# First mixer of a two-layer trunk on eight cores: another order of its branches, unpadded keys, scores by 64-row matmuls

## The chip, the cores and the metric

The kernel runs as one program on 8 cores of one Trainium2 chip. Each core has its own engines: TensorE (PE) for matmuls, VectorE (DVE), ScalarE (ACT), GpSimd (POOL) and SyncE (SP). ACT, POOL and SP also issue DMA transfers, each in the order of its own instructions. The metric is the device time in microseconds of the slowest core. The eight cores share the work by four sequences and two halves of each.

## The reference, cut to what matters

Two layers act on a residual stream x of 1024 columns. The change lies in the first mixer, of the even layer, which joins an attention branch and a gated branch:

```python
# even layer: x += W_o_ab @ concat(A(h), B(h)),  h = RMSNorm(x),  h @ w_in_ab -> [qA | kA | vA | uB | vB]
q, k, v, zu, zv = split(h @ w_in_ab, [512, 640, 768, 1280])
q = _rms(q.reshape(bn, L, 8, 64), q_norm)          # 8 query heads of 64
k = _rms(k.reshape(bn, L, 2, 64), k_norm)          # 2 key heads (groups), each for 4 query heads
# A: a block of 128 queries reads the keys of its own block and of the one before (window 128)
s = einsum('...qhgd,...khd->...hgqk', q, k) * ATTN_SCALE + bias
p = softmax(concatenate([s, sink]))[..., :-1]
o = einsum('...hgqk,...khd->...qhgd', p, v)
# B: u * (W_s v + b), W_s a causal 128 x 128 matrix per channel group, v normed, in chunks of 128
# odd layer: x += W_o_c @ (RMSNorm_head(HGRN2(q, f, i)) * sigmoid(g))
# each layer: x += SwiGLU(RMSNorm(x))
```

Prompts are 4 sequences of 4096 positions; 128 samples take one further step each.

## The kernel before

A core holds 18 blocks of 128 positions, two of them in front of its own 16, and 16 samples. Four stages take blocks 0 to 4, 5 to 9, 10 to 13 with the samples, and 14 to 17 through both layers; each streams the weights again. In block 0 only keys and values are computed.

Nothing of the order of instructions is written by hand. `plan` names the steps of each stage (`P.step` with the engines that may run it, `fetch` for a weight tile of 512 KB), and `Planner.schedule` then places them: it simulates the five engines with costs from `Meter`, takes the step that is due first among those that are ready, and so fixes each engine's list before the program is built. A changed price or a changed order of the steps in `plan` therefore moves instructions far away, too. Two stages overlap: while one is in its feed-forward, the next one's mixer is spread between its matmuls.

The steps of the first mixer (`l0`): `norm` (scale, transpose on PE at L646, `h_t`), then `qk` for each block: `kv` (L669, 8 matmuls of 256 columns) and `q` (L669, 8 of 512), squares on ACT, `qk_sum` on DVE, an inverse root `qkr` on POOL, `kn` and `qn` on DVE, `kg` on DVE or POOL, the transposes `qk_t` (L711, five of 128 columns: four of queries and one of keys), and copies out of PSUM. Of keys there are two copies `kc`, into a tile `kT` of 256 columns: group 0 goes to rows 0 to 63 of its left half, group 1 to rows 64 to 127 of its right half, and the rest holds zeros, filled once by `fill_k` into the six slots of the pool pK. `qc` copies 512 columns of queries. `u` (L681 or L669) makes the other half of the gated branch with ACT's `ug` behind it. Then follows for each block `gate_v`: `g` (L669), the activation `gl` on ACT, norm statistics on DVE and `gr` on POOL, `xh`, `mix` (L738, eight matmuls with 64 stationary columns), `t1`, and the product `gm`; and `attn`: four scores `s` (L747, two groups by two key blocks `kb`), `exp_s` on ACT, `p` on DVE (times a table of exponentials of the bias), `pv` (L757), `den`, `rec`, `ot` on DVE, the transposes `o_t` (L766) and a copy `ao`. `out_proj` (L669, `op`) ends it.

The tables of the bias are exponentials that ACT makes itself, `exp_tab` after a load by `load_tb` on SP; the sums of the spatial matrix come from PE (`ws_sums`, L1006) after `load_ws`. `first_fetches` names the seven weight tiles of the mixer (kv, q0, q1, u0, u1, g0, g1), fetched by POOL (L1928) in this order; a tile's slot is free for the next fetch when the last step that reads it has run. Copies out of PSUM run through one helper (L1015).

The samples of the third stage have state updates later on (`new_s`, L991), matmuls with a contraction of 16 rows.

## Time and profile before

| | us |
|---|---|
| time, median of 3 | 1624.31 (1621.37 to 1626.4) |
| the profiled execution's own time | 1623.95 |
| its span on the slowest core | 1622.4 |
| the eight cores' spans | 1614.7 to 1622.4 |
| PE busy | 1577.0 (97%) |
| DVE, ACT, POOL busy | 967.9, 659.7, 420.5 |

The span is the time from the first to the last instruction of a core. Busy times are those of instructions at work; a row of PE's timeline merges neighbouring matmuls of one line and shape, and its duration runs to the end of the last, which overlaps the start of the next row by some 0.17 us. Bracketed times at a row's end are idle time ahead of it and what ended that. The granted clock is a share of full speed, and of the two levels, 1.2 and 2.4 GHz, 1.00 is the higher.

### The profile page before, as it was taken

What the parts mean: (1) busy time and instruction counts of PE and PEld (TensorE: products, weight loads), DVE (VectorE), ACT (ScalarE), POOL (GpSimd) and SP (SyncE); (2) the same over time, 40 slices, a digit from 0 to 9 for tenths busy, and PEclk for the clock granted to TensorE, in tenths of its full rate; (3) what the DMA queues carried; (4) which work ended last, traced back from release to release, by engine and by line L of the source; (5) the groups of instructions that cost most, each with busy time, mean ns of one, the idle gap of its engine ahead of it and who ended that gap; (6) DMA issues with size and microseconds to landing.
All of it is one profiled execution on the core that took longest, in us unless ns stands there. A gap on an engine that the chain in (4) does not pass through costs nothing.

```text
span 1622.4 us, 34514 instructions; the slowest of 8 cores (1614.7 to 1622.4 us)
## 1 busy us (share of the span) xinstructions
PE 1577.0 (97%) x11831; PEld 973.2 (60%) x11831; DVE 967.9 (60%) x2103; ACT 659.7 (41%) x1484; POOL 420.5 (26%) x744
## 2 busy tenths in 40 slices
PE   6889999999999999999999999999999999999998
PEld 3444445766666766566565666675664577675443
DVE  6765645765556876664545655466655577765533
ACT  3834324544326653252322523364443375443400
POOL 5352122112222223341312312222213221222110
PEclk9999999999999999999999999999999999999999
DMA  9777799978959989979699798889586577566951
GB/s 198 161 116 128 144 166 189 165 118 145 182 113 200 177 158 189 168 198 232 199 200 211 149 198 173 203 162 203 139 182 143 167 207 190 174 180 229 284 210 75
DMA packets 79866, 284.91 MB, mean 176 GB/s; under 512 B 9056, under 2 KB 10752, under 8 KB 79664
## 3 DMA queue, kind: packets, MB, share of 16 engines
q0 software_dynamic: 56112, 202.92, 65.3%
q1 hardware_dynamic: 17152, 61.90, 11.5%
q10 hardware_dynamic: 6432, 17.88, 2.9%
q8 instruction: 99, 1.62, 0.4%
q14 instruction: 71, 0.58, 0.1%
HBM read 373.84 MB, written 50.36 MB: 261 GB/s over the span
## 4 chain that ended last, share of the span: by engine, by line
PE 91%; DMA 2%; issue 2%; POOL 2%; DVE 2%; ACT 1%; SPq 0%; ACTq 0%; DVEq 0%; POOLq 0%
PE bank L681 46%; PE bank L669 30%; PE bank L908 6%; DMA X<-xin 2%; PE bank L646 2%; POOL st L1846 1%; PE bank L747 1%; DMA wt<-wall 1%; PE bank L981 1%; PE bank L757 1%; PE bank L906 1%; PE bank L675 0%; PE bank L961 0%; PE bank L888 0%; PE bank L927 0%
## 5 line engine op out<-in xcount | busy, mean ns | idle before, releaser
L681 PE MATMUL bank<-hT,wt 128*128 128x320 bf16 (+3 forms) x5184 | 822.7, 314 | 1.9 <-ACT p L1167 0.6
L681 PEld LDWEIGHTS bank<-hT,wt 128*128 128x128 bf16 x5184 | 497.3, 98 | 266.1 <-issue 9.6
L669 PE MATMUL bank<-wt,af 128*128 128x512 bf16 x1452 | 328.2, 380 | 1.5 <-DVE af L1544 0.9
L1928 POOL DMA_DIRECT2D wt<-wall x269 | 154.4, 576 | 550.2 <-PE bank L681 330.0
L1184 ACT ACTIVATE ft<-bank 128x320 f32<-128x320 f32 (+3 forms) x264 | 122.4, 465 | 373.9 <-PE bank L681 365.0
L1532 DVE SCALAR_TENSOR_TENSOR ft<-ft,bank 128x320 f32<-128x320 f32 (+3 forms) x264 | 137.1, 521 | 190.5 <-ACT ft L1184 189.6
L669 PEld LDWEIGHTS bank<-wt,af 128*128 128x128 bf16 x1452 | 139.7, 98 | 160.0 <-issue 5.3
L1544 DVE TENSOR_TENSOR af<-ft,bank 128x320 bf16<-128x320 f32 (+3 forms) x264 | 137.6, 522 | 59.0 <-PE bank L681 40.8
L1526 DVE SCALAR_TENSOR_TENSOR X<-bank,X 128x512 f32<-128x512 f32 (+1 forms) x140 | 92.9, 665 | 132.6 <-PE bank L669 132.2
L1926 POOL DMA_DIRECT2D wt<-wsc x124 | 70.0, 566 | 268.5 <-PE bank L681 162.2
L1846 POOL TENSOR_TENSOR st<-st,mhalf 128x1 f32<-128x1 f32 (+5 forms) x153 | 130.1, 850 | 22.8 <-DVE qkd L1794 0.2
L1129 ACT ACTIVATE hb<-X 128x1024 bf16<-128x1024 f32 (+1 forms) x72 | 73.3, 1018 | 142.3 <-DVE X L1517 53.2
L908 PE MATMUL bank<-wt,hT 128*128 128x256 bf16 x1056 | 125.6, 273 | 0.7 <-DVE hT L1335 0.5
L669 PE MATMUL bank<-wt,aTm 128*128 128x512 bf16 x528 | 121.7, 379 | 0.2 <-issue 0.2
L908 PEld LDWEIGHTS bank<-wt,hT 128*128 128x128 bf16 x1056 | 102.1, 98 | 17.9 <-issue 1.6
L1843 POOL TENSOR_SCALAR st<-st 128x1 f32<-128x1 f32 (+5 forms) x153 | 36.3, 237 | 283.8 <-ACT hb L1129 147.2
L669 PE MATMUL bank<-wt,hT 128*128 128x512 bf16 (+3 forms) x440 | 86.2, 351 | 2.5 <-DVE hT L1335 1.3
L1335 DVE TENSOR_TENSOR hT<-bank,par_sb 128x1024 bf16<-128x1024 bf16 x68 | 81.2, 1216 | 8.1 <-PE bank L646 7.4
L669 PEld LDWEIGHTS bank<-wt,aTm 128*128 128x128 bf16 x528 | 51.2, 98 | 56.8 <-issue 0.3
L1517 DVE TENSOR_TENSOR X<-bank,X 128x512 f32<-128x512 f32 (+1 forms) x70 | 46.6, 667 | 49.0 <-PE bank L669 49.0
L669 PEld LDWEIGHTS bank<-wt,hT 128*128 128x128 bf16 (+1 forms) x440 | 42.9, 100 | 37.2 <-issue 4.7
L1019 ACT ACTIVATE hb<-X,st 128x1024 bf16<-128x1024 f32 (+1 forms) x41 | 45.5, 1116 | 33.4 <-POOL st L1846 27.5
(207 smaller groups left out, 1442.8 us busy)
## 6 DMA issues: line engine op xcount, KB each, us to landing
wt<-wall POOLq DMA_DIRECT2D x249, 512.0 KB, 10.3
wt<-wsc POOLq DMA_DIRECT2D x112, 512.0 KB, 6.8
wsc<-wt SPq DMA_DIRECT2D x52, 512.0 KB, 9.7
X<-sin SPq DMA_DIRECT2D x32, 512.0 KB, 8.4
X<-xin SPq DMA_DIRECT2D x18, 512.0 KB, 10.4
y<-X ACTq DMA_DIRECT2D x16, 512.0 KB, 10.1
sts<-X ACTq DMA_DIRECT2D x16, 512.0 KB, 6.0
wt<-wall POOLq DMA_DIRECT2D x20, 384.0 KB, 9.0
```

The costliest lines, as they stand in the source:

```text
L669: i = self.e.matmul(out, lhsT=src(k)[:, st.sl(blk)], rhs=wsel(k), start=(k == 0), stop=(k == nk - 1))
L681: i = self.e.matmul(out, lhsT=w.ap[:, w0 + k * 128:w0 + k * 128 + 128], rhs=h[:, k, lo:lo + n], start=(k == 0), stop=(k == 7))
L908: r = self.e.matmul(b.ap[:, i * 256:(i + 1) * 256], lhsT=h[:, k, st.sl(blk)], rhs=w.ap[:, k * 256:(k + 1) * 256], start=(k == 0), stop=(k ...
L1129: self.e.activation(out=hb.ap[:, 0:c], in_=x.ap[:, 0:c], func=AF.Square, scale=1.0 / 32.0, accum_out=s.ap[:, 0:1]).then_inc(*self.up("sums ...
L1184: self.e.activation(out=t.ap[:, 0:n], in_=b.ap[:, 0:n], func=AF.Tanh, scale=0.5).then_inc(*self.up("tg", st.i, l, j, ti))
L1335: self.e.tensor_tensor(out=self.K.hT[st.par][:, :, st.sl(blk)], in0=b.bf[:, 0:1024].rearrange("p (k n) -> p k n", k=8), in1=gain.unsqueeze ...
L1526: self.e.scalar_tensor_tensor(out=xs, in0=b.ap[:, 0:wd], scalar=0.5, in1=xs, op0=ALU.mult, op1=ALU.add).then_inc(*self.up("rd", l, kg, hal ...
L1532: self.e.scalar_tensor_tensor(out=t.ap[:, 0:n], in0=t.ap[:, 0:n], scalar=1.0, in1=b.ap[:, 0:n], op0=ALU.add, op1=ALU.mult).then_inc(*self. ...
L1544: self.e.tensor_tensor(out=a.ap[:, lo:lo + n], in0=t.ap[:, 0:n], in1=b.ap[:, 0:n], op=ALU.mult).then_inc(*self.up("ac", st.i, l, j, ti))
L1846: self.e.tensor_tensor(out=t.ap[0:rw, o:o + n], in0=t.ap[0:rw, i:i + n], in1=self.K.mhalf[0:rw, 0:n], op=ALU.pow).then_inc(*self.up(*done))
L1926: self.e.dma_start(out=b.ap[:, 0:cols], in_=K.wsc[K.WIDX[name]][:, 0:cols]).then_inc(*self.land(b, "w", name, si))
L1928: self.e.dma_start(out=b.ap[:, 0:cols], in_=K.wall[K.WIDX[name]][:, 0:cols]).then_inc(*self.land(b, "w", name, si))
```

## The change

There are three parts. In `l0` the gate branch of all blocks stands first, then the other half `u`, then keys and queries of all blocks, then attention; the weights of the first stage are fetched in that order (g0, g1, u0, u1, kv, q0, q1), and the loads of the spatial matrix and of the bias tables wait for other arrivals. Keys and queries leave PSUM in one copy `kq` of 640 columns (128 of keys alone in block 0), whose columns 512 to 640 hold both groups' keys, one in rows 0 to 63, the other in rows 64 to 127; the padded tiles, their pool and the fills are gone, and pool p12 has 15 tiles, not 13. A score contracts the 64 rows of its group, and in `attn` the two groups of a key block stand next to each other. Besides, the price of a matmul in `Meter` has its factor of 1.5 for all contractions under 64 rows, where it had it for those between 16 and 128.

```diff
--- before.py
+++ after.py
...
@@ -82,7 +82,7 @@
                 mv, lt = k["rhs"], k["lhsT"]
                 n = mv.free_size() if callable(mv.free_size) else mv.free_size
                 kk = lt.partition_size()
-            n *= 1.5 if 16 < kk < 128 and n > 128 else 1
+            n *= 1.5 if kk < 64 and n > 128 else 1
             if name != "transpose" and lt.shape[-1] == 32 and n >= 128:
                 n *= 0.25
             return max(n / 2400.0 * (4 if mv.dtype == F32 and name != "transpose" else 1) + 0.0025, 0.027)
@@ -702,7 +702,7 @@
 
     def qk_t(self, st, blk):
         t, full = self.tile("qn", blk), blk in st.body
-        b = self.take("bank", ("qkT", blk), [("qc", blk) if full else ("kc", 1, blk)])
+        b = self.take("bank", ("qkT", blk), [("kq", blk)])
         self.wait_clear(b)
         self.wait_ge(*self.at("kg", blk))
         if full:
@@ -739,12 +739,14 @@
         i.then_inc(*self.up("mix", blk))
 
     def s(self, blk, g, kb):
-        kk, q = self.tile("kT", blk - 1 + kb), self.tile("qT", blk)
+
+
+        kk, q, gs = self.tile("kq", blk - 1 + kb), self.tile("kq", blk), slice(64 * g, 64 * g + 64)
         b = self.take("bank", ("s", blk, g, kb), [("e", blk, g, kb)])
         self.wait_clear(b)
-        self.wait_ge(*self.at("kc", g, blk - 1 + kb))
-        self.wait_ge(*self.at("qc", blk))
-        self.e.matmul(b.ap, lhsT=kk.ap[:, g * 128:(g + 1) * 128], rhs=q.ap[:, 0:512], start=True, stop=True).then_inc(*self.up("s", blk, g, kb))
+        self.wait_ge(*self.at("kq", blk - 1 + kb))
+        self.wait_ge(*self.at("kq", blk))
+        self.e.matmul(b.ap, lhsT=kk.ap[gs, 512:640], rhs=q.ap[gs, 0:512], start=True, stop=True).then_inc(*self.up("s", blk, g, kb))
 
     def pv(self, blk, g):
         p, v = [self.tile("PT", blk, g, kb) for kb in range(2)], [self.tile("V", blk - 1 + kb) for kb in range(2)]
@@ -1035,23 +1037,14 @@
         self.wait_ge(*self.at("vones"))
         self.copy(v.ap.rearrange("p (g d) -> p g d", g=2)[:, :, 0:64], b.ap[:, 128:256].rearrange("p (g d) -> p g d", g=2)).then_inc(*self.up("v", blk))
 
-    def kc(self, st, g, blk):
-        b = self.tile("qkT", blk)
-        if g == 0:
-            kk = self.take("pK", ("kT", blk), [("s", blk, x, 1) for x in range(2) if blk in st.body] + [("s", blk + 1, x, 0) for x in range(2) if blk != LAST])
-            self.wait_clear(kk)
-            self.wait_ge(*self.at("qkT", blk))
-            self.wait_ge(*self.at("kzero"))
-        else:
-            kk = self.tile("kT", blk)
-            self.wait_ge(*self.at("kc", 0, blk))
-        self.copy(kk.ap[g * 64:g * 64 + 64, g * 128:g * 128 + 128], b.bf[g * 64:g * 64 + 64, 512:640]).then_inc(*self.up("kc", g, blk))
-
-    def qc(self, blk):
-        b, q = self.tile("qkT", blk), self.take("p12", ("qT", blk), [("s", blk, g, kb) for g in range(2) for kb in range(2)])
-        self.wait_clear(q)
-        self.wait_ge(*self.at("kc", 1, blk))
-        self.copy(q.ap[:, 0:512], b.bf[:, 0:512]).then_inc(*self.up("qc", blk))
+    def kq(self, st, blk):
+
+        c0 = 0 if blk in st.body else 512
+        b, kq = self.tile("qkT", blk), self.take("p12", ("kq", blk), [("s", blk, g, kb) for g in range(2) for kb in range(2) if c0 == 0]
+                                                 + [("s", blk + 1, g, 0) for g in range(2) if blk != LAST])
+        self.wait_clear(kq)
+        self.wait_ge(*self.at("qkT", blk))
+        self.copy(kq.ap[:, c0:640], b.bf[:, c0:640]).then_inc(*self.up("kq", blk))
 
     def ao(self, st, blk):
         b = self.tile("oT", blk)
@@ -1735,11 +1728,6 @@
         if i == 5:
             r.then_inc(*self.up("vones"))
 
-    def fill_k(self, i):
-        r = self.e.memset(self.K.pK[:, i, :], 0.0)
-        if i == 5:
-            r.then_inc(*self.up("kzero"))
-
     def ones(self):
         self.e.memset(self.K.onesB[:], 1.0).then_inc(*self.up("ones"))
 
@@ -1948,13 +1936,13 @@
     def load_tb(self, kb):
         x = self.take("X", ("tb", kb), [("Tb", kb)])
         self.wait_clear(x)
-        self.wait_ge(*self.at("w", "u1", 0))
+        self.wait_ge(*self.at("w", "kv", 0))
         self.e.dma_start(out=x.ap, in_=self.K.tb_d[kb]).then_inc(*self.land(x, "tb", kb))
 
     def load_ws(self):
         x = self.take("X", ("ws",), [("WsT",)])
         self.wait_clear(x)
-        self.wait_ge(*self.at("w", "u0", 0))
+        self.wait_ge(*self.at("X", 1))
         self.e.dma_start(out=x.ap, in_=self.K.wsT_d.rearrange("p g t -> p (g t)")).then_inc(*self.land(x, "ws"))
 
     def load_bs(self):
@@ -2060,9 +2048,9 @@
     def first_fetches(st):
         tl = tiles(0, st.width)
         return dict(
-            kv=[("kv", b) for b in st.allb], q0=[("q", b) for b in st.body], q1=[("q", b) for b in st.body],
+            g0=[("g", b) for b in st.body], g1=[("g", b) for b in st.body],
             u0=[("u", st.i, ti, c) for ti in range(len(tl)) for c in (0, 1)], u1=[("u", st.i, ti, c) for ti in range(len(tl)) for c in (2, 3)],
-            g0=[("g", b) for b in st.body], g1=[("g", b) for b in st.body])
+            kv=[("kv", b) for b in st.allb], q0=[("q", b) for b in st.body], q1=[("q", b) for b in st.body])
 
     def qk(st, blk):
         full = blk in st.body
@@ -2088,10 +2076,7 @@
             put(Scalar.put_nv, nbytes=65536, given=("nv_out",))
         P.step("act dve", Either.v, st, blk)
         P.step("pe", Tensor.qk_t, st, blk)
-        for g in range(2):
-            P.step("act dve", Either.kc, st, g, blk)
-        if full:
-            P.step("act dve", Either.qc, blk)
+        P.step("act dve", Either.kq, st, blk)
 
     def attn_s(st):
         P.step("dve", Vector.k_s)
@@ -2140,9 +2125,10 @@
         P.step("dve pool", VectorOrGpsimd.gm, st, blk, uparts)
 
     def attn(st, blk):
-        for g in range(2):
-            for kb in range(2):
+        for kb in range(2):
+            for g in range(2):
                 P.step("pe", Tensor.s, blk, g, kb)
+            for g in range(2):
                 P.step("act", Scalar.exp_s, blk, g, kb)
                 P.step("dve", Vector.p, blk, g, kb)
         for g in range(2):
@@ -2162,14 +2148,15 @@
             fetch("kall", st, [("sS",)])
             fetch("vall", st, [("pvS",)])
         norm(st, st.allb, 0)
-        for blk in st.allb:
-            qk(st, blk)
+        for blk in st.body:
+            gate_v(st, blk)
         for ti, (lo, n) in enumerate(tiles(0, st.width)):
             for c in range(4):
                 P.step("pe", Tensor.u, st, ti, lo, n, c)
                 P.step("act", Scalar.ug, st, ti, lo, n, c)
+        for blk in st.allb:
+            qk(st, blk)
         for blk in st.body:
-            gate_v(st, blk)
             if blk != SB:
                 attn(st, blk)
         out_proj(st, 0)
@@ -2351,7 +2338,6 @@
     P.step("dve", Vector.fills)
     for i in range(6):
         P.step("dve", Vector.fill_v, i, after=[])
-        P.step("dve", Vector.fill_k, i)
     P.at(0, 0)
     A, B, C, Dd = STAGES
     for i, b in enumerate(A.kv):
@@ -2361,7 +2347,7 @@
     for i, (x, ends) in enumerate(first_fetches(A).items()):
         if held(x, 1) == 0:
             ends = ends + first_fetches(B)[x]
-        fetch(x, A, ends, prio=-2.5 + 0.02 * i if i < 3 else -0.06 + 0.03 * i, after=("X", 1) if x == "kv" else None)
+        fetch(x, A, ends, prio=-2.5 + 0.02 * i if i < 3 else -0.06 + 0.03 * i, after=("X", 1) if x == "g0" else None)
     P.at(0, 1)
     setup()
     P.at(0, 0)
@@ -2448,8 +2434,7 @@
         pool("af", 12, WM, BF16)
         pool("ft", 2, 512, F32)
         pool("p25", 10, 640, F32)
-        pool("p12", 13, 640, BF16, title="p")
-        K.pK = pool("pK", 6, 256, BF16, title="kT")
+        pool("p12", 15, 640, BF16, title="p")
         K.pV = pool("pV", 6, 130, BF16, title="vt")
         pool("st", 18, 10, F32)
         pool("sm", 4, 64, F32)
```

The start of PE's list (L646 norm transposes, L669 with 256 columns keys and values, with 512 queries or gate branch or out projection, L681 other half, L711 key and query transposes, L1006 or L1008 sums of the spatial matrix, L738 mixing), before:

```order
L646 MATMUL bank<-identB,hb 128x128 x40
L669 MATMUL bank<-wt,hT 128x256 x40
L711 MATMUL bank<-identB,p 128x128
L669 MATMUL bank<-wt,hT 128x512 x32
L681 MATMUL bank<-hT,wt 128x512 x8
L711 MATMUL bank<-identB,p 128x128 x5
L681 MATMUL bank<-hT,wt 128x512 x8
L711 MATMUL bank<-identB,p 128x128 x5
L681 MATMUL bank<-hT,wt 128x512 x8
L711 MATMUL bank<-identB,p 128x128 x5
```

and after:

```order
L646 MATMUL bank<-identB,hb 128x128 x40
L1008 MATMUL bank<-mixing,onesB 64x128 x8
L669 MATMUL bank<-wt,hT 128x512 x32
L681 MATMUL bank<-hT,wt 128x512 x8
L738 MATMUL bank<-mixing,p 64x128 x16
L681 MATMUL bank<-hT,wt 128x512 x8
L738 MATMUL bank<-mixing,p 64x128 x8
L681 MATMUL bank<-hT,wt 128x512 x16
L738 MATMUL bank<-mixing,p 64x128 x8
L669 MATMUL bank<-wt,hT 128x256 x16
L669 MATMUL bank<-wt,hT 128x512 x8
L669 MATMUL bank<-wt,hT 128x256 x8
```

Keys and values have moved from the second row to the tenth, behind the sums, the gate matmuls, the other half and all mixing of the stage.

The second stage's attention, between matmuls of the first stage's feed-forward (L669 with af, its down projection), before (L747 scores, L757 value matmuls, L766 output transposes):

```order
L747 MATMUL bank<-p,kT 128x512
L669 MATMUL bank<-wt,af 128x512 x11
L766 MATMUL bank<-identB,p 128x128 x4
L747 MATMUL bank<-p,kT 128x512 x3
L669 MATMUL bank<-wt,af 128x512 x22
L738 MATMUL bank<-mixing,p 64x128 x8
L757 MATMUL bank<-vt,p 128x65 x16
L669 MATMUL bank<-wt,hT 128x512 x8
L747 MATMUL bank<-p,kT 128x512 x2
L669 MATMUL bank<-wt,af 128x512 x11
L766 MATMUL bank<-identB,p 128x128 x4
L747 MATMUL bank<-p,kT 128x512 x2
```

and after (L749, L759, L768):

```order
L749 MATMUL bank<-p 128x512
L669 MATMUL bank<-wt,af 128x512 x11
L749 MATMUL bank<-p 128x512 x3
L711 MATMUL bank<-identB,p 128x128 x5
L669 MATMUL bank<-wt,af 128x512 x11
L749 MATMUL bank<-p 128x512
L759 MATMUL bank<-vt,p 128x65 x8
L749 MATMUL bank<-p 128x512 x2
L759 MATMUL bank<-vt,p 128x65 x8
L749 MATMUL bank<-p 128x512
L669 MATMUL bank<-wt,af 128x512 x11
L768 MATMUL bank<-identB,p 128x128 x4
```

Scores of five blocks now stand between single groups of down projection, in runs of one to three, and mixing and gate matmuls are no longer among them.

The last stage's first mixer, from its first keys and gate matmuls on, before (L681 with 264 columns is the feed-forward of the stage ahead):

```order
L669 MATMUL bank<-wt,hT 128x256 x8
L669 MATMUL bank<-wt,hT 128x512 x8
L669 MATMUL bank<-wt,hT 128x256 x8
L669 MATMUL bank<-wt,hT 128x512 x24
L711 MATMUL bank<-identB,p 128x128 x5
L747 MATMUL bank<-p,kT 128x512
L711 MATMUL bank<-identB,p 128x128 x5
L738 MATMUL bank<-mixing,p 64x128 x8
L747 MATMUL bank<-p,kT 128x512 x7
L681 MATMUL bank<-hT,wt 128x264 x32
L757 MATMUL bank<-vt,p 128x65 x16
L646 MATMUL bank<-identB,hb 128x128 x8
```

and after:

```order
L669 MATMUL bank<-wt,hT 128x512 x16
L669 MATMUL bank<-wt,hT 128x256 x8
L669 MATMUL bank<-wt,hT 128x512 x8
L669 MATMUL bank<-wt,hT 128x256 x8
L669 MATMUL bank<-wt,hT 128x512 x8
L738 MATMUL bank<-mixing,p 64x128 x16
L681 MATMUL bank<-hT,wt 128x264 x32
L711 MATMUL bank<-identB,p 128x128 x10
L749 MATMUL bank<-p 128x512
L681 MATMUL bank<-hT,wt 128x264 x8
L646 MATMUL bank<-identB,hb 128x128 x8
L681 MATMUL bank<-hT,wt 128x264 x16
```

Both blocks' key transposes now follow the gate matmuls and a group of feed-forward, and only one score stands before the next group.

## Rows read from the trace of the kernel before

**Rows 1.** Head of the page: the span, and PE's busy time, share and instructions.

```profile
span 1622.4 us, 34514 instructions; the slowest of 8 cores (1614.7 to 1622.4 us)
...
PE 1577.0 (97%) x11831; PEld 973.2 (60%) x11831; DVE 967.9 (60%) x2103; ACT 659.7 (41%) x1484; POOL 420.5 (26%) x744
```

**Rows 2.** Windows, first 200 us: length, busy time by engine, granted clock, DMA share, GB/s.

```profile
0.00:20.70 20.70, 4.79 (x40) 3.87 (x41) 13.57 (x45) 8.38 (x14) 13.00 (x31) 1.00 0.90 204
20.70:45.00 24.30, 23.91 (x146) 13.12 (x144) 13.68 (x37) 10.95 (x24) 11.60 (x12) 1.00 1.03 199
45.00:80.00 35.00, 29.46 (x253) 16.99 (x252) 28.35 (x74) 29.53 (x50) 13.49 (x26) 1.00 0.71 153
80.00:92.00 12.00, 8.15 (x59) 4.31 (x57) 9.20 (x23) 3.00 (x8) 10.47 (x11) 0.86 0.09 18
...
110.00:200.00 90.00, 90.00 (x539) 43.25 (x537) 52.62 (x126) 34.52 (x52) 19.79 (x35) 1.00 0.82 138
```

**Rows 3.** PE timeline, first stage: start, duration, instruction, count, idle ahead and releaser.

```profile
20.76 6.13 PE L669 MATMUL bank<-wt,hT 128*128 128x256 bf16 x40
...
85.32 0.55 PE L738 MATMUL bank<-mixing,p 128*64 128x128 bf16 x8 [3.85 <-ACT vt L1015]
```

**Rows 4.** Windows behind two waits, first and last stage (seventh figure: granted clock).

```profile
85.00:88.60 3.60, 3.28 (x23) 2.12 (x24) 3.60 (x12) 1.32 (x5) 3.37 (x3) 0.56 0.02 5
...
894.40:897.80 3.40, 3.16 (x18) 1.49 (x19) 2.94 (x9) 1.59 (x4) 1.25 (x3) 0.50 1.06 251
```

**Rows 5.** PE timeline, the last stage's keys, queries, gate matmuls and first scores.

```profile
883.20 8.82 PE L669 MATMUL bank<-wt,hT 128*128 128x256 bf16 x48
892.31 0.44 PE L711 MATMUL bank<-identB,p 128*128 128x128 bf16 x5 [0.29 <-DVE p L1815]
894.64 0.59 PE L747 MATMUL bank<-p,kT 128*128 128x512 bf16 x1 [1.89 <-ACT p L1015]
...
899.33 3.76 PE L681 MATMUL bank<-hT,wt 128*128 128x264 bf16 x32 [0.61 <-ACT p L1167]
```

**Rows 6.** Windows, the third stage's first mixer.

```profile
640.00:700.00 60.00, 59.75 (x374) 32.88 (x373) 36.36 (x62) 19.70 (x38) 22.48 (x37) 1.00 0.95 196
700.00:740.00 40.00, 39.61 (x364) 28.78 (x363) 24.00 (x61) 16.75 (x33) 14.24 (x22) 1.00 0.80 185
```

**Rows 7.** POOL timeline: issues of the first weights, and of the first feed-forward weights.

```profile
9.44 1.84 POOL L1928 DMA_DIRECT2D wt<-wall  x3 [1.06 <-DMA X<-xin]
...
68.09 1.71 POOL L1928 DMA_DIRECT2D wt<-wall  x3
```

**Rows 8.** DMA issues of 0 to 110 us: count, KB each, median us to landing.

```profile
wt<-wall POOLq DMA_DIRECT2D x21, 512.0 KB, 13.3
```

**Rows 9.** PE timeline: sample matmuls of 16 rows (L991) among full ones.

```profile
1367.90 0.39 PE L991 MATMUL bank<-hb,mixing 16*128 16x512 bf16 x2
...
1499.11 0.39 PE L991 MATMUL bank<-hb,mixing 16*128 16x512 bf16 x1
1499.43 7.08 PE L681 MATMUL bank<-hT,wt 128*128 128x512 bf16 x32
1506.44 0.38 PE L991 MATMUL bank<-hb,mixing 16*128 16x512 bf16 x1
```

**Rows 10.** ACT timeline: table load and first exponentials of attention.

```profile
45.18 1.28 ACT L1263 ACT_TABLE_LOAD   x1
...
48.39 2.04 ACT L1167 ACTIVATE p<-bank 128x512 bf16<-128x512 f32 x4
```

**Rows 11.** PE groups by line and shape: the scores (busy us, mean ns).

```profile
L747 PE MATMUL bank<-p,kT 128*128 128x512 bf16 x68 | 20.6, 396 | 1.9 <-ACT p L1015 1.9
```

**Rows 12.** Groups by shape, 0 to 700 us: copies out of PSUM on DVE.

```profile
L1015 DVE COPY p<-bank 128x512 bf16<-128x512 bf16 x11 | 4.5, 420 | 2.6 <-PE bank L888 2.2
...
L1015 DVE COPY p<-bank 128x640 bf16<-128x640 bf16 x7 | 3.4, 490 | 3.8 <-PE bank L888 3.8
...
L1015 DVE COPY kT<-bank 64x128 bf16<-64x128 bf16 x13 | 2.9, 221 | 3.1 <-PE bank L711 2.3 <-ACT kT L1015 0.2
```

More of the change, by code:

```diff
@@ L41 @@
 SHARED = dict(
-    const=("id0", "id1", "identB", "identF", "mask0", "maskT", "qz", "mhalf", "vones", "kzero", "ones", "rst1", "rst", "sel", "one",
+    const=("id0", "id1", "identB", "identF", "mask0", "maskT", "qz", "mhalf", "vones", "ones", "rst1", "rst", "sel", "one",
            "state0", "bsG", "lb0", "lb1", "lb2", "gains", "qkd", "esB", "es8", "WsT", "wsm", "wsum", "Tb"),
```

## The prediction

> **What bounds the kernel now.** I read the page's busy shares first: TensorE (PE) works 1577.0 of 1622.4 us [rows 1]. So a change can win only what PE waits, runs slowly or does in vain, and it loses whatever it adds to PE. The table by windows then says where the waits are [rows 2]: PE stands still for 0.39 us between 20.7 and 45, for 5.54 between 45 and 80 and for 3.85 between 80 and 92, 9.8 us in all, and for nothing between 110 and 200. Next come PE's own rows for the places that the change touches: the first dense matmul at 20.76 and a wait of 3.85 us at 85.32, for ScalarE's (ACT's) copy of the gate branch [rows 3]; after that wait the granted clock is 0.56 for 3.6 us [rows 4]: of the two levels, 1.2 and 2.4 GHz, mostly the lower, at a cost of (1 - 0.56) x 3.6 = 1.6 us. The last stage's first mixer has the same shape: waits of 0.29, 1.89 and 0.61 us around its first scores [rows 5], and 3.4 us at a clock of 0.50 [rows 4], which is 1.7 us, 4.5 us together. The third stage waits 0.25 + 0.39 us [rows 6]. The second stage's attention lies inside the gap-free 110 to 200. The order of the instructions is the same word for word in both kernels from the end of the first stage's feed-forward (about 232 us) to 640, and again from about 1460 to the end, so these stretches, the end among them, can only shift.
>
> **The first stage.** (a) The gate branch now comes first, and its first matmul needs both of its weight tiles. They are the first two of the three transfers that GpSimd (POOL) issues from 9.44 to 11.28 [rows 7]; the second is out at about 10.7, and with the median of 13.3 us to landing in that stretch [rows 8] PE can begin at 24.0, not at 20.76: **+3.2 us**. The spatial matrix, whose sums now stand ahead of the gate matmuls, leaves SyncE when X's second tile is there, as POOL's first transfer does, so it lands at some 9.4 + 13.3 = 22.7 and needs a cast on ACT: the same 24. (Its 0.5 MB among the first transfers are 2.6 us at the 204 GB/s of that window [rows 2], which the 13.3 leaves room for. The mask tables still leave with the fifth weight tile, and behind them on SyncE stand the second stage's inputs, as before.) (b) From 24.0 PE has 96 matmuls of 512 columns (gate, the other half, queries) at 0.216 (32 of them fill the 7.01 us from 1499.43 to 1506.44, less a switch of 0.10 [rows 9]), 20.7 us; 40 of 256 columns, 6.13 with the slow start that before has in them too [rows 3]; and about 1.6 us (estimate) of mixing, first transposes and switches. It has issued the last query at 52.4. ACT then squares it (0.6), copies keys and values of an earlier block whose norm still passes through POOL (I allow 2.4), and only then loads the exponential's table and builds two masks, 3.2 us from the load's start to the first exponential [rows 10]. First exponential: 58.6, where before has 48.39. PE has 15 transposes and 7 scores, some 1.9 us, to fill 6.2: it waits 4.3. (c) From the first exponential to the first out projection lie four exponentials (2.04 us [rows 10]), products with the mask, the value matmul, a division, a transpose, a copy and a product: I put 6.1 us, with 2.8 of PE's work in them, a wait of 3.3. After that each block's 4 us of PE work cover the next block's 2 us of exponentials. New waits **+7.6 us**, between 3 (all but the table filled) and 11. (d) The waits of before go: the gate branch is done long ago when its products are wanted, and the second stage's norms and queries run after, not between, the attention. That is **-9.8 us**, and **-1.6** of slow clock. The new gap may bring a slow clock itself, but little work stands behind it: **+0.5**, between 0 and 1.7. (e) 16 scores stand there in five groups with seven pairs: 5 x 0.20 of switches less 7 x 0.216 gives **-0.5** (both prices below). Sum: 3.2 + 7.6 - 9.8 - 1.6 + 0.5 - 0.5 = **-0.6 us**, from -6 to +4.5.
>
> **Scores by 64 rows.** A score of 512 columns is one of 68 [rows 11] and takes 0.216 us whether the contraction has 128 rows, half of them zeros, or 64. What a smaller contraction can bring is that two run beside each other: two matmuls of the samples' mixing, 16 rows each in different rows of the array, take the 0.39 us that one takes [rows 9], so a pair saves 0.216. What it costs is the change of form: from the start of a lone small matmul at 1499.11 to the next full one at 1499.43 are 0.32, 0.10 more than a matmul; and the 32 full ones after it take 7.01 until the next small one starts, 0.10 more than 32 x 0.216 [rows 9]. A group of small ones thus pays 0.20 for going in and out, and a pair standing alone earns nothing: 0.216 against 0.20. In the new order the scores stand in 35 groups of 1 to 5, since the planner spreads them as their exponentials are due, and alternate between the two halves, so that 24 pairs form. Outside the first stage there are 30 groups and 17 pairs: 30 x 0.20 - 17 x 0.216 = +2.3. The planner, moved by the new prices, also puts the mixing of the gate branch (64 columns, its own form) in 14 groups, not 17: -0.6; and the samples' state updates (16 rows) in 19, not 14: 5 x (0.20 + 0.216) = +2.1, as a split pair is lost too. PE has no waits there to take this up, so **+3.8 us**, from +1.5 (a switch at half that price) to +7.5 (no pair runs side by side).
>
> **Copies and fills.** Per block two key copies of 0.22 and a query copy of 0.42 become one of 640 columns, 0.49 where before has that shape [rows 12]: -0.4 us on VectorE or ACT. They are 60% and 41% busy, so it counts only as a shorter chain from keys to scores, which the timetables hold already. The six fills go from VectorE's first microseconds, when it waits for data anyway: nothing. One tile now holds a block's keys and queries until the next block's scores; 15 tiles for 13 pay for that.
>
> **Last stage.** Before, its queries of block 14 end about 885.9 (the group at 883.20 of 8.82 us [rows 5], less the matmuls behind them, priced as above), and its key transposes start at 892.31: the chain through ACT, VectorE and POOL takes 6.4 us. Now keys and queries of 14 and 15 stand behind the gate matmuls, and only mixing (0.7) and 32 gate matmuls of the feed-forward (3.7, from the 3.76 of the row at 899.33) lie between the last query and the transposes of both blocks. So PE waits 6.4 - 4.4 = 2.0, with some 0.6 for the score behind it and perhaps 0.4 of slow clock, 3.0 us where before loses 4.5: **-1.5**, from -4 (the score's cover reaches) to +1.5 (a wait as long as the 3.85 with its slow clock). **Third stage:** there the waits are 0.64 us in all; half of them gone is **-0.3**, from -0.6 to +1.
>
> **Sum.** -0.6 + 3.8 - 1.5 - 0.3 = +1.4 us on the profiled execution's 1623.95 (span 1622.4 and 1.55 around it): 1625.4. The median shown, 1624.31, lies 0.4 above that execution; I say **1625**. The first stage was bought twice: what its new order removes, it gives back as a later start and a later first exponential.
>
> **Rivals.** *Faster: the gaps of the new order are filled.* If keys of the first blocks are ready when the last query is issued (a chain of 6.4 us has begun for blocks 0 to 2 some 5 to 8 us earlier, which speaks for it), the first exponential comes 2.4 us sooner and PE works through the rest: new waits 3 instead of 7.6 and no slow clock, -5.1; in the last stage the same gives 0 to 0.5 for 3.0, some -2.7. 1625.4 - 7.8 = 1617.6. Against it: table and masks, 3.2 us, lie in series whatever comes ahead. *Slower: the first feed-forward weights come too late.* Before, POOL issues the first three of them at 68.09 [rows 7], long ahead of their use. Now the slots of the queue of weights are taken by keys' and queries' tiles until the second stage has used them, and these three wait for the slots of the first out projection, which ends at 80.4 by the timetable (first at 64.7, 64 x 0.216 and 1.9 more). Behind three norms on POOL they leave at about 84.5; PE wants the first at about 95, after 14.7 us of the second stage's matmuls. With 10.5 us to landing nothing is lost; with the 13.3 of [rows 8] 2.8 us, and each of the next tiles may come 0.5 to 1 late again; with the slow clock behind such a wait (1.6) the price is 4 to 6: 1625.4 + 5 = 1630.4. It decides if landing takes over 10.5 us. Against it: the transfers of that stretch have little beside them (PE's own use is slow there). *The scores do not run side by side.* If 64-row halves share something that the 16-row ones don't, 24 x 0.216 = 5.2 come back, 1.5 of them under the first stage's waits: 1629.1. By that the change would not do what it is named for. *The change of form is free for the scores.* If each switch of theirs hides, the 30 x 0.20 go and 1619.4 is left; the 0.10 in and the 0.10 out of [rows 9], seen at every group there, speak against it. The Trainium skill ("TensorEngine Tiling (Array Packing)", Theoretical Speedup) gives up to 2x for contractions of 64, by which the 68 scores would be 7.3 us cheaper. Its Key Properties say that a change of the tiling mode drains the engine, and with the drain's price in this trace, 0.20 a group, most of that is gone.
>
> **How the numbers follow.** The forecast, with its own range of 1620 to 1630, has 0.51; the filled gaps 0.24; the late weights 0.13; no pairs 0.07; free switches 0.05. A measurement of this kernel tells some 0.3%, 4.9 us, from no change: below 1619.4 is faster, above 1629.2 slower. The filled gaps lie mostly below, the free switches half, with a small part of the forecast: 0.28. The late weights lie above, the missing pairs at the edge, and a part of the forecast: 0.19. The rest, 0.53, is within. The range goes from 1615, a bit under the filled gaps, to 1630.5.
>
> **What would show it.** In the profile after, the first gate matmul at 24 and the first exponential at 58.6 bear out the first stage; a wait of some 4 us before it and none of over 1 us from 65 to 110 the cover. At 85 to 100 a wait for weights would be the slower rival. Lone scores should be 0.32 apart from the next full matmul, and a group of two take 0.39; two in 0.6 would be the third rival. In the last stage one wait of about 2 us ahead of the transposes replaces three. The prediction is wrong if PE works less in 110 to 1500 than before, if the first out projection starts before 61 us, or if new waits appear in the second stage's attention, where the order now packs five blocks into eight groups of down projection.

## The result, and the profile after

The changed kernel takes 1633.39 us (median of 4) beside 1624.03 for the kernel before: 1.0055 times as long, with a 95% interval of 1.0041 to 1.0068, some 9 us. That is slower, where 1625 and a range of 1615 to 1630.5 were forecast. One of the four runs, 1935.85 us, had a lowered clock on one die all through; such runs are left out of the ratios, intervals and ranges given here, and the other three took 1631.64 to 1633.41 us.

To see where, I counted the matmuls of each core in both traces (there are 11831 in either; two cores' traces lack some 145 of them, which the order identifies) and took, for the matmul that starts at a given time in the kernel before, how much later the same one by count starts in the other kernel, as the median of the eight cores. At the times below the order has come back to the same place.

| start in the kernel before, us | 120 | 240 | 640 | 860 | 1000 | 1300 | 1460 | 1600 |
|---|---|---|---|---|---|---|---|---|
| changed kernel, later by us | +0.2 | +1.1 | +0.6 | +4.1 | +5.5 | +6.0 | +8.4 | +8.1 |

So the first 240 us cost 1.1, the third stage's first mixer 3.5 (640 to 860), the last stage's 1.4 (860 to 1000) and the samples' updates 2.4 (1300 to 1460). From 240 to 640 the order is the same in both, and single cores differ by -3.4 to +2.5 us there, so a stretch of one core tells little. The losses of the third and the last stage and of the updates are on every core (1.5 to 4.1, 0.5 to 3.1, and 2.5 on all); as medians of the cores' own differences they are 4.0, 2.2 and 2.5. A figure for a stretch is therefore good to about 1 us, and a figure over 240 to 640 to less.

The head of the page after, as in [rows 1]; its slowest core is core 0, and the rows behind it are of core 1, as those of before:

```profile
span 1630.1 us, 34424 instructions; the slowest of 8 cores (1624.7 to 1630.1 us)
...
PE 1581.8 (97%) x11831; PEld 972.3 (60%) x11831; DVE 964.3 (59%) x2070; ACT 643.4 (39%) x1460; POOL 422.2 (26%) x745
```

Windows of the first stage, columns as in [rows 2]:

```profile
20.70:45.00 24.30, 22.40 (x141) 11.17 (x140) 15.43 (x42) 7.96 (x13) 7.95 (x14) 1.00 1.03 190
45.00:80.00 35.00, 30.91 (x213) 16.06 (x212) 24.70 (x70) 23.35 (x42) 14.71 (x20) 0.85 0.66 148
80.00:92.00 12.00, 11.26 (x90) 6.77 (x89) 9.16 (x11) 7.10 (x13) 6.83 (x14) 1.00 0.65 103
```

PE's timeline there, for [rows 3]:

```profile
23.20 0.64 PE L1008 MATMUL bank<-mixing,onesB 128*64 128x128 bf16 x8 [1.90 <-ACT mixing L1260]
23.77 8.72 PE L669 MATMUL bank<-wt,hT 128*128 128x512 bf16 x32
...
58.12 0.69 PE L711 MATMUL bank<-identB,p 128*128 128x128 bf16 x5 [2.36 <-DVE p L1353]
...
65.89 4.70 PE L669 MATMUL bank<-wt,aTm 128*128 128x512 bf16 x16
```

And ACT's, for [rows 10]:

```profile
55.02 1.28 ACT L1256 ACT_TABLE_LOAD   x1
...
58.22 2.04 ACT L1160 ACTIVATE p<-bank 128x512 bf16<-128x512 f32 x4
```

The times of the new order's plan come out within 1.2 us: the gate branch starts at 23.77, the first exponential at 58.22, the first out projection at 65.89. What fills them is not what was planned. PE waits 1.90 + 4.09 + 0.74 us in the three windows where before waited 0.39 + 5.54 + 3.85, and the granted clock is 0.85 in 45 to 80 where before has 1.00. Priced as the prediction prices it, that is (1 - 0.85) x 35 = 5.25 us, against 3.05 us of waits and 1.6 of slow clock that are gone. In shorter windows:

```profile
55.00:60.00 5.00, 2.49 (x15) 1.27 (x15) 2.44 (x7) 4.97 (x8) 2.43 (x2) 0.78 0.93 342
60.00:65.00 5.00, 4.25 (x30) 1.95 (x31) 4.32 (x15) 5.00 (x11) 0.00 (x0) 0.50 0.06 22
```

From 55 to 60 PE works half the time, on scores of 64 rows and transposes; from 60 to 65 its clock is at the lower level.

Scores of the second stage on PE's timeline (64 rows in, 512 columns):

```profile
168.01 0.39 PE L749 MATMUL bank<-p 64*128 64x512 bf16 x1
168.33 0.41 PE L759 MATMUL bank<-vt,p 128*128 128x65 bf16 x8
168.68 0.39 PE L749 MATMUL bank<-p 64*128 64x512 bf16 x2
169.00 0.42 PE L759 MATMUL bank<-vt,p 128*128 128x65 bf16 x8
```

Two take the 0.39 and the 0.32 to the next row that one takes: pairs do run side by side, and a lone score pays the change of form (from full matmuls to the smaller form and back), as [rows 9] had it.

Third stage, PE's timeline, with POOL's own row for the product that PE waits for:

```profile
705.36 2.34 PE L681 MATMUL bank<-hT,wt 128*128 128x320 bf16 x16
709.35 0.39 PE L824 MATMUL bank<-identF,p 16*128 16x16 f32 x4 [1.65 <-POOL p L1876]
709.67 5.11 PE L681 MATMUL bank<-hT,wt 128*128 128x320 bf16 x24
...
724.59 0.54 PE L795 MATMUL bank<-p,wt 128*128 128x8 bf16 x16 [0.98 <-DVE p L1478]
```

```profile
702.25 1.99 POOL L1834 TENSOR_TENSOR st<-st,mhalf 128x10 f32<-128x10 f32 x1
704.21 1.26 POOL L1868 TENSOR_TENSOR p<-p,X 16x512 f32<-16x512 f32 x1
...
706.49 1.26 POOL L1876 TENSOR_TENSOR p<-p 16x512 f32<-16x512 f32 x1
707.95 1.25 POOL L1876 TENSOR_TENSOR p<-p 16x512 f32<-16x512 f32 x1 [0.20 <-POOL p L1876]
```

L824 transposes the samples' part of the gate branch. Its norm and four products on POOL have moved ahead with the gate branch, between the roots of the keys' norms, and the 24 matmuls behind the wait take 5.11 us where 16 just ahead take 2.34, so 1.6 us more than 3.5. The clock is mostly at the lower level for the first of them:

```profile
709.60:712.00 2.40, 2.40 (x13) 1.40 (x12) 0.13 (x1) 0.00 (x0) 2.07 (x5) 0.54 0.54 65
```

In [rows 6] this stretch had waits of 0.64 us.

Last stage, PE's timeline for [rows 5], and its windows for [rows 4]:

```profile
884.02 8.82 PE L669 MATMUL bank<-wt,hT 128*128 128x512 bf16 x48
892.77 0.64 PE L738 MATMUL bank<-mixing,p 128*64 128x128 bf16 x16
897.73 5.31 PE L681 MATMUL bank<-hT,wt 128*128 128x264 bf16 x32 [4.32 <-DMA wt<-wall]
902.88 0.98 PE L711 MATMUL bank<-identB,p 128*128 128x128 bf16 x10
904.06 0.37 PE L749 MATMUL bank<-p 64*128 64x512 bf16 x1 [0.20 <-DVE p L1017]
905.74 1.06 PE L681 MATMUL bank<-hT,wt 128*128 128x264 bf16 x8 [1.30 <-DMA wt<-wall]
```

```profile
897.70:900.00 2.30, 2.27 (x11) 1.57 (x12) 0.00 (x0) 0.00 (x0) 1.84 (x1) 0.50 1.10 146
900.00:903.00 3.00, 3.00 (x26) 2.40 (x25) 1.86 (x5) 1.82 (x4) 0.28 (x1) 0.84 1.07 113
```

The long wait is for the first weight of the feed-forward, which POOL issued when the down projection had freed its slot:

```profile
884.79 1.17 POOL L1916 DMA_DIRECT2D wt<-wall  x2 [6.24 <-PE bank L669]
```

It is used 12.9 us after that. In the kernel before the issue is this one:

```profile
883.97 0.62 POOL L1928 DMA_DIRECT2D wt<-wall  x1 [6.24 <-PE bank L669]
```

There 15.4 us lay between it and the same matmuls at 899.33 [rows 5], with attention in them.

The samples' updates in PE's groups by shape (busy us, mean ns), after:

```profile
L993 PE MATMUL bank<-hb,mixing 16*128 16x512 bf16 x32 | 8.6, 382 | 0.9 <-DVE X L1692 0.5 <-DVE af L1537 0.4
```

and the same group of the kernel before:

```profile
L991 PE MATMUL bank<-hb,mixing 16*128 16x512 bf16 x32 | 7.2, 381 | 1.3 <-DVE X L1699 0.5 <-DVE p L1622 0.4 <-DVE af L1544 0.4
```

The same 32 matmuls are 1.4 us longer busy, as fewer of them overlap.

### The profile page after: what moved, and what is told of

It reads as the page before. It is cut to its first block, busy times and chain, and to the rows that moved or that the text cites. A ratio compares the mean times of both kernels' runs of the same rounds, so it can differ in the third digit from the quotient of the medians.

```text
span 1630.1 us, 34424 instructions; the slowest of 8 cores (1624.7 to 1630.1 us)
## 1 busy us (share of the span) xinstructions
PE 1581.8 (97%) x11831; PEld 972.3 (60%) x11831; DVE 964.3 (59%) x2070; ACT 643.4 (39%) x1460; POOL 422.2 (26%) x745
## 3 DMA queue, kind: packets, MB, share of 16 engines
q1 hardware_dynamic: 17152, 61.90, 12.2%
## 4 chain that ended last, share of the span: by engine, by line
PE 90%; DMA 4%; POOL 2%; issue 2%; DVE 1%; ACT 1%; SPq 0%; POOLq 0%; DVEq 0%; ACTq 0%
PE bank L681 46%; PE bank L669 30%; PE bank L910 6%; DMA X<-xin 2%; DMA wt<-wall 2%; PE bank L646 1%; POOL st L1834 1%; DMA X<-wsT 1%; PE bank L749 1%; PE bank L759 1%; PE bank L983 1%; PE bank L675 0%; PE bank L908 0%; PE bank L963 0%; PE bank L929 0%
## 5 line engine op out<-in xcount | busy, mean ns | idle before, releaser
L681 PE MATMUL bank<-hT,wt 128*128 128x320 bf16 (+3 forms) x5184 | 826.6, 315 | 7.5 <-DMA wt<-wall 5.7
L681 PEld LDWEIGHTS bank<-hT,wt 128*128 128x128 bf16 x5184 | 498.5, 98 | 274.3 <-issue 15.4
L669 PE MATMUL bank<-wt,af 128*128 128x512 bf16 x1452 | 328.4, 380 | 1.5 <-DVE af L1537 0.9
L669 PEld LDWEIGHTS bank<-wt,af 128*128 128x128 bf16 x1452 | 138.7, 98 | 161.7 <-issue 9.4
L1834 POOL TENSOR_TENSOR st<-st,mhalf 128x1 f32<-128x1 f32 (+4 forms) x153 | 129.3, 845 | 23.7 <-POOL st L1831 1.3
L669 PE MATMUL bank<-wt,aTm 128*128 128x512 bf16 x528 | 122.8, 381 | 0.0
L1831 POOL TENSOR_SCALAR st<-st 128x1 f32<-128x1 f32 (+4 forms) x153 | 36.4, 238 | 245.7 <-ACT hb L1122 133.5
L669 PE MATMUL bank<-wt,hT 128*128 128x512 bf16 (+3 forms) x440 | 85.0, 346 | 0.7 <-DVE hT L1328 0.7
L669 PEld LDWEIGHTS bank<-wt,aTm 128*128 128x128 bf16 x528 | 51.3, 98 | 56.8 <-issue 1.3
L669 PEld LDWEIGHTS bank<-wt,hT 128*128 128x128 bf16 (+1 forms) x440 | 42.1, 98 | 36.3 <-issue 3.9
```

The source lines that it names most:

```text
L669: i = self.e.matmul(out, lhsT=src(k)[:, st.sl(blk)], rhs=wsel(k), start=(k == 0), stop=(k == nk - 1))
L681: i = self.e.matmul(out, lhsT=w.ap[:, w0 + k * 128:w0 + k * 128 + 128], rhs=h[:, k, lo:lo + n], start=(k == 0), stop=(k == 7))
L1834: self.e.tensor_tensor(out=t.ap[0:rw, o:o + n], in0=t.ap[0:rw, i:i + n], in1=self.K.mhalf[0:rw, 0:n], op=ALU.pow).then_inc(*self.up(*done))
```

## The experiments

Starts at a time are counted as in the table above, against the trace of the kernel before. The chips differ by some microseconds, and on the first one the kernel before itself spread from 1626.7 to 1635.8 us, so a stretch tells more than a whole time does.

**Full rows.**

```diff
-lhsT=kk.ap[gs, 512:640], rhs=q.ap[gs, 0:512]
+lhsT=kk.ap[:, 512:640], rhs=q.ap[:, 0:512]
```

> The changed kernel with one thing other: each score contracts all 128 rows of its key and query tiles, not the 64 of its group, so it adds up both groups' products (its scores are not the reference's). The order of every engine is the same word for word. My theory: pairs of 64-row scores run beside each other (24 x 0.216 = 5.2 us saved) and each of 35 groups pays 0.20 us for the change of form, so full rows take away both: about 2 us faster than the changed kernel, 1631. Rival, the 64-row scores don't run in pairs: 6 to 7 us faster, 1626. Rival, the change of form is free for them: 4 to 5 us slower, 1638.

Ratio to before 0.9999 (0.9984 to 1.0014). The start differences are -1.8 at 240, -0.3 at 860 and +3.9 at 1600, so 2.9 us less than the changed kernel at 240 and 4.2 at 1600. In the rows a lone score is 0.21 from the next full matmul and two take 0.59:

```profile
168.28 0.38 PE L749 MATMUL bank<-p 128*128 128x512 bf16 x1
168.49 0.41 PE L759 MATMUL bank<-vt,p 128*128 128x65 bf16 x8
168.73 0.59 PE L749 MATMUL bank<-p 128*128 128x512 bf16 x2
```

Against 0.32 and 0.39 above, both prices stand: 0.10 for each change of form, 0.2 for a pair. The second stage (120 to 240) loses 1.7 us by the 64-row form, which is 14 groups x 0.20 less 5 pairs x 0.216; the third and the last lose nothing by it, as pairs and switches balance. The gain is larger than I expected by some 2 us. About 1.3 of the 4.2 arise from 240 to 640, where no matmul differs; 1.2 arise in the first 120 us, and there the rows change the clock. In the same order its window is

```profile
45.00:80.00 35.00, 30.10 (x222) 16.24 (x220) 25.62 (x72) 23.75 (x42) 15.64 (x21) 0.95 0.65 139
```

so 0.95 (0.90 on one core) where the changed kernel has 0.85 on all eight: 1.75 us of slow clock and not 5.25. Six other runs below with the new order and 64-row scores in the first stage have 0.85 there on every core, whether the price of the updates, the later stages or the pairing differ; the two with the new order and full scores have 0.95 to 1.00. Starts at 120 us go the same way, with some overlap: with full rows 1.0 to 2.5 us ahead of the kernel before, with 64 rows between 1.3 ahead and 0.6 behind. Whether it is the rows themselves or the time that pairs leave PE idle is not separated. No pairs, the first rival, is out by the rows.

**Price.**

```diff
-n *= 1.5 if kk < 64 and n > 128 else 1
+n *= 1.5 if 16 < kk < 64 and n > 128 else 1
```

> The changed kernel with the planner's factor of 1.5 only for contractions of 17 to 63 rows, so that the samples' state updates (16 rows) have their old price and the scores the new one. In the order these updates stand in 14 groups again, not 19; the scores' 35 groups stay. My theory: the 2.5 us that the changed kernel loses between 1300 and 1460 us on every core come from that, so 2.5 us faster than the changed kernel, 1631. Rival, that loss comes from elsewhere (transfers, the shifted order ahead): the same time, 1633.

Ratio 1.0015 (0.9982 to 1.0047). Between 1300 and 1460 it loses 0.3 us and not 2.4, with the updates back at 7.2 us:

```profile
L993 PE MATMUL bank<-hb,mixing 16*128 16x512 bf16 x32 | 7.2, 381 | 1.3 <-DVE X L1692 0.5 <-DVE p L1615 0.4 <-DVE af L1537 0.4
```

The cause of this loss is shown: the planner's price, which splits the updates into 19 groups where they stood in 14. The whole time says less; starts are +8.4 at 1300 already, more than in the changed kernel, with 6.5 at 860.

**Keys and scores alone**, first mixer in its old order:

```diff
-        for blk in st.body:
-            gate_v(st, blk)
+        for blk in st.allb:
+            qk(st, blk)
...
-        for blk in st.allb:
-            qk(st, blk)
         for blk in st.body:
+            gate_v(st, blk)
             if blk != SB:
                 attn(st, blk)
```

> The changed kernel with the first mixer, its first fetches and its loads in the old order; unpadded keys, one copy, 64-row scores and the new price stay. Scores stand in 30 groups with 25 pairs. My theory: 30 x 0.20 - 25 x 0.216 = +0.6 us and +2.5 for the split state updates, little else: 1626 to 1628, with the waits of the third stage's samples and of the last stage's weights gone. Rival, keys and scores are the cost and the order is harmless: 1632 to 1634. Rival, the shorter copies gain by themselves: 1621 or less.

Ratio 0.9988 (0.9972 to 1.0003): no worse than before. By starts 0.0 at 240, +0.8 at 860, +1.3 at 1000, then 2.5 for the updates, +4.2 at 1600. So the third and the last stage don't lose by keys and scores; the rival of a loss of 8 to 10 us falls.

**Order alone**, on the kernel before, with its fetches and loads:

```diff
-        for blk in st.allb:
-            qk(st, blk)
+        for blk in st.body:
+            gate_v(st, blk)
...
+        for blk in st.allb:
+            qk(st, blk)
         for blk in st.body:
-            gate_v(st, blk)
             if blk != SB:
```

> The kernel before with the new order of the first mixer, of its first fetches and of its loads; padded keys, three copies, full scores and the old price stay. My theory: the order costs 3 us in the third stage (samples' waits) and 2 in the last (weights come late) and nothing in the first: 1629 to 1631. Rival, the order is harmless and costs come from the scores: 1624. Rival, the order without the one copy is worse as the chain from keys to scores is longer in it: 1633 or more.

Ratio 0.9984 (0.9971 to 0.9997), where I had expected 5 us more. By starts -2.7 at 240, +0.7 at 860, +2.9 at 1000, +1.8 at 1600. The losses came where expected, 2.4 and 2.2 us; what I had missed is that the order gains 2.7 in the first 240 us when the scores are full ones. The granted clock in 45 to 80 is 0.95 to 1.00 on its cores, and no score pays a change of form.

**Old order in stages 3 and 4.**

```diff
+        if st.i < 2:
+            for blk in st.body:
+                gate_v(st, blk)
...
+        else:
+            for blk in st.allb:
+                qk(st, blk)
...
```

> The changed kernel with the new order of the first mixer and its fetches in stages 1 and 2 only; stages 3 and 4 have the old one. Theory: the order loses 3 to 3.5 us between 640 and 860 us (samples' gate branch and attention wait) and 1.4 between 860 and 1000 (gate weights come late), so both stretches are as in the kernel before and the time is 4 to 5 us under the changed kernel; the 2.4 us of the split state updates stay. Rival, what is lost in those stretches comes from the 64-row scores and their copies: no gain.

1623.65, 1627.54 and 1628.25 us. The kernel before has only one time to set beside these, 1622.62, so there is no ratio for this run and the next three. By starts: -0.1 at 640, +0.1 at 860, 0.0 at 1000, and 2.5 for the updates. Both losses are gone with the order.

**Samples' gate branch late.**

```diff
         for blk in st.body:
-            gate_v(st, blk)
+            if blk != SB:
+                gate_v(st, blk)
...
             if blk != SB:
                 attn(st, blk)
+            else:
+                gate_v(st, blk)
```

> The changed kernel with one step of the third stage moved: the samples' part of the gate branch stands behind keys, queries and attention again, as in the kernel before; all else keeps the new order. Theory: PE stands behind the samples' transposes, which wait 1.65 us for GpSimd's two products and are followed by a slow clock (5.11 us for 24 matmuls that need 3.2), so the stretch 640 to 860 us loses 3 us of its 3.5. Rival, that stretch is slowed by the new order as a whole (other waits take the place): under 1 us gained.

1628.33 to 1632.16 us. Between 640 and 860 it loses 0.8 us where the changed kernel loses 3.5, and POOL makes the products 94 us later, at 800.35 and not 706.49:

```profile
800.35 1.26 POOL L1876 TENSOR_TENSOR p<-p 16x512 f32<-16x512 f32 x1
```

So 2.7 of 3.5 us come from this one step; the wait of 0.98 for the samples' scores is gone with it. In the last stage it loses 2.8, not 1.4, so the whole gains less: 1.6 at 1600.

**New order in stages 1 and 2 alone, on the kernel before**, with padded keys and full scores:

```diff
+        if st.i < 2:
+            for blk in st.body:
+                gate_v(st, blk)
...
```

> The kernel before (padded keys, full scores, old price) with the new order in stages 1 and 2 only. Theory: the run with the order alone stood 2.7 us ahead of the kernel before at 240 us and lost that in stages 3 and 4, so 2.5 to 3 us faster than the kernel before, all of it before 240. Rival, the head start was that run's weights landing early by chance: no difference.

1619.59, 1622.07 and 1622.83 us; starts -2.3 at 240, -0.8 at 860, -1.6 at 1600. The head start is there again, and stays in part.

**New order in stages 1 and 2, unpadded keys and paired scores.** The planner has to find two free banks for such a step, and the updates have their old price:

```diff
         for kb in range(2):
-            for g in range(2):
-                P.step("pe", Tensor.s, blk, g, kb)
+            P.step("pe", Tensor.s2, blk, kb)
...
+    def s2(self, blk, kb):
+        for g in range(2):
+            self.s(blk, g, kb)
```

> New order in stages 1 and 2 only, one copy of keys and queries, 64-row scores, the old price for the state updates, and the two scores of a key block made one step of the planner, so that a pair is never split: 24 groups with 34 pairs. Theory: 24 x 0.20 - 34 x 0.216 = -2.5 us for the scores and -2.7 for the order: 4 to 5 us faster than the kernel before. Rival, asking for two PSUM banks at once costs waits in the overlapped stages: the same time as before or slower.

1617.99 to 1620.43 us in four runs; starts -1.9 at 240, -3.2 at 860, -5.5 at 1600. Scores now stand like this:

```profile
164.69 0.60 PE L755 MATMUL bank<-p 64*128 64x512 bf16 x4
165.23 2.55 PE L675 MATMUL bank<-wt,af 128*128 128x512 bf16 x11
```

Four take 0.54 to the next row, where a single one takes 0.32.

**Paired scores in the old order of all stages:**

```diff
-            for g in range(2):
-                P.step("pe", Tensor.s, blk, g, kb)
+            P.step("pe", Tensor.s2, blk, kb)
```

> The kernel before with its old order everywhere, one copy of unpadded keys and queries, 64-row scores, and the two scores of a key block as one step of the planner, state updates at their old price: 25 groups, 34 pairs. Theory: 25 x 0.20 - 34 x 0.216 = -2.3 us against the kernel before and nothing else, so with the -2.3 of the early order the 5 us of the kernel that has both. Rival, most of those 5 us come from the order and the pairs give under 1.

Ratio 0.9992 (0.9981 to 1.0004). It starts badly, +3.6 at 240, and from there to 1000 gains 0.9, with +3.7 at 1600. So the 5 us of the run before hang on both edits together: without the new order the first 120 us lose 5.2. There, on core 1, PE waits 7.91 us between 45 and 80, where the kernel before waits 5.54, longest for VectorE's part of the second stage's norm, and the clock is low once more:

```profile
77.33 1.86 PE L675 MATMUL bank<-wt,hT 128*128 128x256 bf16 x8 [2.92 <-DVE hT L1338]
```

```profile
45.00:80.00 35.00, 27.09 (x216) 14.34 (x214) 27.18 (x73) 25.67 (x43) 14.47 (x26) 0.84 0.75 161
```

Why VectorE is later there stays open.

**Longer price of a transfer.**

```diff
-d0, w = max(t + (5.0 if e == "pool" else 4.5), ring[e])
+d0, w = max(t + (9.5 if e == "pool" else 4.5), ring[e])
```

> The changed kernel with a transfer of POOL's queue priced 4.5 us longer in the planner (its first feed-forward weight of the last stages was planned to land some 8 us after its issue and took 12.9). In the order the key transposes of block 14 and four scores stand ahead of the feed-forward's first gate matmuls of 884 to 906 us, not 32 gate matmuls ahead of the transposes. Theory: the wait of 4.3 us for the weight shrinks to under 2, and the stretch 860 to 1000 us loses 0.5 or less against the kernel before, not 1.4. Rival, the chain of the keys then makes the wait: the stretch loses the same.

1648.63 us: the price changes the whole plan, and starts are +12.2 at 640 already. From 860 to 1000 it loses another 4.0. The wait for the weight is gone, and the rival came in its place:

```profile
895.68 5.36 PE L669 MATMUL bank<-wt,hT 128*128 128x512 bf16 x32
902.91 0.41 PE L738 MATMUL bank<-mixing,p 128*64 128x128 bf16 x8 [1.87 <-DVE p L1384]
903.99 0.64 PE L738 MATMUL bank<-mixing,p 128*64 128x128 bf16 x8 [0.67 <-DVE p L1384]
904.57 4.89 PE L669 MATMUL bank<-wt,hT 128*128 128x512 bf16 x16
913.79 0.55 PE L711 MATMUL bank<-identB,p 128*128 128x128 bf16 x5 [4.34 <-DVE p L1803]
```

In these two plans with keys last, the last stage waits for the first weight (4.32 us) or for the keys' chain (4.34 us), whichever the plan puts first. As the price moved the whole plan, this run says no more than that.

**The best kernel again:**

> The kernel with the new order in stages 1 and 2 only, one copy, paired scores and the old price for the state updates, timed again in more rounds: 0.3% faster than the kernel before (4 to 6 us), the interval clear of no change. Rival, the first timing had too few runs of the kernel before to stand against: no difference.

Ratio 0.9981 (0.9966 to 0.9996): faster than the kernel before, by 3 us, and starts of -3.0 at 1600. It beats the kernel before by less than the 4 to 6 us expected, and the changed kernel by starts (+8.1). The early order with full scores already had -1.6, so how much of the 3 us the pairs bring is within the scatter and not shown.

**Three repairs at once:** the old price of the updates, the samples' gate branch late, the old order in the last stage.

```diff
-n *= 1.5 if kk < 64 and n > 128 else 1
+n *= 1.5 if 16 < kk < 64 and n > 128 else 1
...
+        if st.i < 3:
+            for blk in st.body:
+                if blk != SB:
+                    gate_v(st, blk)
...
+        else:
+            for blk in st.allb:
+                qk(st, blk)
```

> The changed kernel with three things put back at once: the old price of the state updates, the samples' gate branch of the third stage behind its attention, and the old order in the last stage; stages 1 to 3 else keep the new order, and the scores stay single 64-row steps. Theory: the three losses are separate, 2.4 us between 1300 and 1460, 2.7 between 640 and 860 and 1.4 between 860 and 1000, so 6 to 7 us under the changed kernel, 1 to 2 over the kernel before. Rival, they are one slip of the planner that turns up elsewhere when one place is mended: under 3 us gained.

Ratio 1.0009 (0.9994 to 1.0024); starts +0.6 at 240, +1.6 at 640, +3.0 at 860, +2.1 at 1000, +1.9 at 1460, +2.5 at 1600. That is 5.6 us under the changed kernel by starts, less than the 6 to 7 expected. The three losses are separate and make most of the 8.1.

## Why the prediction was wrong

- **First stage, -0.6: a near hit by luck.** The marks were right: 24.0 for the start (23.77), 58.6 for the first exponential (58.22), 64.7 for the first out projection (65.89), and the starts at 120 say +0.2. Two of its terms were not. The new waits, +7.6, measured 4.09 + 0.74: 3.3 us ahead of the first exponential where 4.3 were forecast, and 0.75 behind it where 3.3 were. "The new gap may bring a slow clock itself, but little work stands behind it: +0.5, between 0 and 1.7" failed: 0.85 over 35 us is 5.25. PE did slowly what it was to wait for, and the two errors largely cancel. With full rows in the same order the clock is 0.95, so the 64-row scores bring the larger part. Their term here, -0.5, has the wrong sign: they cost some 1.2 us by the starts at 120.
- **Scores, +3.8.** Right in its prices outside the first stage. Pair and switch are in the rows, the second stage's 1.7 us is in the starts (1.7 between the changed kernel and its full-row form), the updates' +2.1 measured 2.4. The rivals of no pairs and of free switches are out.
- **"Third stage: there the waits are 0.64 us in all; half of them gone is -0.3".** This step failed: 3.5 us were lost. It counted only what would go, and did not follow what the new order brings into the stage: the samples' gate branch with four POOL products, and PE standing behind its transposes (1.65 us, a slow stretch of 1.6, and 0.98 for the samples' scores). The run with this step put back shows 2.7 of the 3.5.
- **"So PE waits 6.4 - 4.4 = 2.0 ... -1.5".** This failed too: +1.4 (2.2 core by core). The 32 gate matmuls that I used as cover for the keys' chain wait themselves, for a weight that needs 12.9 us from its issue. The mechanism was written down, as the rival of late feed-forward weights, but priced in the first stage, where no wait for them is seen. The same question, asked of the last stage, would have shown it: before, 15.4 us lie between issue and use, while the new order leaves PE only 8.6 us of matmuls behind the issue (to 893.4), against the 13.3 us to landing of [rows 8]. The waits of 4.32, 0.20 and 1.30 and the 1.6 of slow clock make 7.4 us where 3.0 were forecast. Set against the 4.5 of before that is +2.9, more than the starts show; the rest is not accounted for.
- **Sum.** The two steps make 3.8 + 2.9 = 6.7 us (3.5 + 0.3 and 1.4 + 1.5). With them 1.4 becomes 8.1, the +8.1 of the starts at 1600. That it meets to the tenth is luck: the first stage is 0.8 over its term, and stretches that scatter by 1 us make up for it.

## What to carry to other kernels

When a planner or a list of steps is reordered, follow each moved step of every stage and every kind of block, the odd ones too (here 16 samples), and ask of each wait that goes what now stands alone behind its producer. A matmul that is to cover a wait is cover only if its own operands are there: measure from the issue of its weight. Smaller tiles of the array pay per change of form, so their pairs should be one step that nothing can split; even so they gained nothing by themselves here. Where PE already has gaps, look at the granted clock of the stretch too: here the 64-row scores lowered it.

## What the runs showed of the hardware

Two 64-row matmuls in the two halves of the array take the 0.39 us of one, four take 0.60, and each entry into and exit from that form costs 0.10 us between full matmuls. After the waits of 1.65 us in the third stage and of 4.32 us in the last one the matmuls run slower for a few microseconds (granted clock 0.54 in 709.6 to 712 and 0.50 in 897.7 to 900): the 24 behind the first wait take 1.6 us more than their like ahead of it, the 32 behind the second 5.31 us where [rows 5] has 3.76. Either wait cost some 1.6 us on top. In a stretch with gaps the form of the matmuls matters to the clock: in the first stage, 45 to 80 us, the same order has 0.85 with scores of 64 rows and 0.95 with scores of 128, though a lone score takes PE 0.39 us in one and 0.38 in the other.
